# An output stage by weight rows first, with eight banks open, in a two-layer decoder trunk

## The chip, the cores and the metric

The kernel runs on one core of one Trainium2 chip. The metric is the device time of one execution in microseconds (us), as the median of several runs; lower is better. The engines are TensorE (PE, with its weight loads as PEld), VectorE (DVE), ScalarE (ACT), GpSimd (POOL) and SyncE (SP, which only issues transfers here). SyncE and ScalarE each have a DMA queue of their own: q1 in the profile is SyncE's, q10 ScalarE's.

## The reference

A trunk of two layers over 512 tokens of width 1024, all in float32. Every layer is FFN, token mixer, FFN; the mixer is retention in layer 0 and an S5 state space layer in layer 1. Each of the six sublayers is normalised and modulated by shift, scale and gate, which come from a vector c through `ada_w`. Cut to what matters here:

```python
c_act = jax.nn.silu(c)
for i in range(DEPTH):
    mods = jnp.split(c_act @ ada_w[i] + ada_b[i], N_MOD, axis=-1)
    sh1, sc1, g1, sh2, sc2, g2, sh3, sc3, g3 = mods
    h = modulate(rms_norm(x, norm_g[i, 0]), sh1, sc1)
    x = x + 0.5 * g1[:, None, :] * swiglu_ffn(h, ffn_w_in[i, 0], ffn_w_out[i, 0])
    h = modulate(rms_norm(x, norm_g[i, 1]), sh2, sc2)
    m = retention(...) if i % N_MIXERS == 0 else s5_layer(...)
    x = x + g2[:, None, :] * m
    h = modulate(rms_norm(x, norm_g[i, 2]), sh3, sc3)
    x = x + 0.5 * g3[:, None, :] * swiglu_ffn(h, ffn_w_in[i, 1], ffn_w_out[i, 1])
return rms_norm(x, final_g)
```

The S5 layer is a complex diagonal recurrence in 64 groups of 16 channels, then gelu and a gated linear unit of 1024 to 2 x 1024. The FFN's hidden width is 2816.

## The kernel before

The residual stream `x_sb` lies in SBUF with channels on the partitions: eight tiles of 128 channels by 512 tokens. Every large product is made of three matmuls: a weight and an activation are each split into a high part in TensorE's float32 format and a low rest, and low x high, high x low and high x high are summed (`mm3`, lines 1784 to 1786).

Weights come in chunks: up to eight blocks of 128 rows by 256 columns (1 MB), in two buffers `w_raw[0]` and `w_raw[1]`. For each chunk SyncE issues the load (line 321) once the chunk two before it is split, ScalarE makes `w_hi` in two halves (line 550, `split_hi`) once the weights have landed and PE has used the chunk before the last, VectorE makes `w_lo` in two halves (lines 966 and 971, `split_lo`), and PE runs the chunk. Each engine's order is the order of the program; a wait holds up all that stands behind it on that engine.

The FFN's output stage (`out_phase`) is the third FFN's (`f == 2`) part that matters. The gated tiles `g_hi` and `g_lo` hold 22 row blocks of 512 tokens, and the stage takes four pairs of output tiles one after the other, each through three chunks (`FFN_OUT = (8, 8, 6)` rows) into two PSUM banks. After a pair's last chunk VectorE adds the two tiles to `x_sb` (residual, line 1246), ScalarE squares them for the next norm (lines 666 and 670), VectorE sums the squares (line 991). For this FFN ScalarE also makes the mixer's input tile `u` from each finished tile, stores it to memory (`u_tile`, lines 633 and 637) and loads it back in another layout one pair later (`us_load`, line 644).

In the same stage the modulation of the next sublayers is computed. It takes four quarters of two halves; a half is two pieces of 512 KB (`ada_raw<-in_ada_w`, line 328) in two buffers, which SyncE loads and VectorE reduces against silu(c) (line 976). SyncE may load a piece once VectorE has used the piece two before it. SyncE's order for a pair is weights c0, weights c1, half, weights c2, half; VectorE's is the split of the next chunk and then, for c0 and c1, a half.

The mixer needs a table of 2 MB for each of its eight blocks (1.5 MB from `rec`, 0.5 MB from `lag_rec`). ScalarE's queue loads tables 0 and 1 in the middle of the output stage (`first_tables`, lines 660 and 661), into `h_hi` and `h_lo`, which are dead by then. Tables 2 to 5 (lines 859 and 860) go into `g_hi`'s place when the stage is over, tables 6 and 7 after the gelu of block 0. For each block PE makes the inputs of the scan (`states`, line 2188) and the part of the output inside a chunk (`chunk_outputs`, line 2200), VectorE runs the scan (line 1689 and its neighbours), PE adds the outputs from the states (`outputs`, line 2207), ScalarE takes the gelu (line 884), SyncE sends it to memory in one layout and back in another (lines 434 and 440), ScalarE and VectorE split it (`gelu_hi` at line 550, `gelu_lo` at line 1703), and PE runs it through the first chunks of the gated linear unit. `Y_USED` places the low half of output 0 on VectorE behind the scan of block 3.

Of the kernel before, what the change touches and what calls it, by code (L numbers as in the profile page):

```python
# [7 lines left out]
F32 = mybir.dt.float32  # L8
F32R = mybir.dt.float32r
# [4 lines left out]
P = 128  # L14
# [87 lines left out]
def build(nc, ins, out):  # L102
    pos_d = ins["positions"]
    ctx = ExitStack()
    with ctx:
# [69 lines left out]
        gelu_hi, gelu_lo = sb("gelu_hi", [P, KT, L], F32R, g_at + 4 * HB), sb("gelu_lo", [P, KT, L], F32R, pz_at)  # L175
# [8 lines left out]
        tb += [sb(f"tb{2 + k}", [P, REC], F32, g_at + k * HB) for k in range(4)]  # L184
# [132 lines left out]
        def _(sp):  # L317
# [12 lines left out]
            def ffn(f):  # L330
# [217 lines left out]
        def _(act):  # L548
# [125 lines left out]
            def out_phase(n0, chunks, pair0, final=False, begun=False, then=None, hop=False, early=None):  # L674
                m = len(chunks)
                def body(j, begun=False, early=None):
                    n = j * (2 * m) + n0
                    for dp in range(2):
                        for c in range(m):
# [12 lines left out]
                            if hop and c == 1 and j * 2 + dp:  # L692
                                for t in range(2):
                                    us_load(j * 4 + 2 * dp - 2 + t)
                        square(j * 2 + (pair0 + dp), j * 4 + 2 * dp, final_gain if final else None)
                        if hop:
                            if j * 2 + dp == 0:
                                act.wait_ge(scale_u, 1)
                            for t in range(2):
                                u_tile(j * 4 + 2 * dp + t)  # L700
                if final or begun or then or early:
                    for j in range(2):
                        body(j, begun and j == 0, early if j else None)
                        if then:
                            then(j)
                else:
                    with act.Fori(0, 2) as j:
                        body(j)

            def ffn(f, last=False):  # L710
# [51 lines left out]
                if f == 2:  # L762
                    act.wait_ge(c_row_in, 32)
                    nc.scalar.activation(csil[:], csil[:], ACT.Silu).then_inc(csil_done, 1)
                out_phase(n0 + 2 * FFN_PAIRS, FFN_OUT, OUT_PAIRS * (SUB[f] + 1), last,
                          then=first_tables if f == 2 else None, hop=f == 2,
# [84 lines left out]
            def s5():  # L851
                A = nc.scalar.activation
                def y_hi(b):
                    act.wait_ge(yt_in[b % 3], 16 * (b // 3 + 1))
                    copy(gelu_hi[:, b], y_in[b % 3]).then_inc(a5_hi, 1)

                def tables_in(bs):
                    for b in bs:
                        act.dma_start(tables[b][:, 0:R_MT], rec[b]).then_inc(tb_in[b], 16)
                        act.dma_start(tables[b][:, R_MT:REC], lag_rec[b]).then_inc(tb_in[b], 16)  # L860
# [95 lines left out]
        def _(dve):  # L956
# [284 lines left out]

            def residual(j, dp, t):

                st.wait()
                tile, bank = j * 4 + (2 * dp + t), 2 * dp + t
                V.scalar_tensor_tensor(out=x_sb[:, tile], in0=ps[:, bank], scalar=coef[:, tile:tile + 1],
                                       in1=x_sb[:, tile], op0=ALU.mult, op1=ALU.add
                                       ).then_inc((x_half, x_done)[t], 1)

            def out_phase(n0, chunks, pair0, last=False, ada=None, begun=False, early=None):  # L1250
# [25 lines left out]
                body(1, last, early=early)  # L1276

            def ffn(f, last=False):
# [54 lines left out]
                if f == 2:  # L1333
                    begin_hop()
                    dve.wait_ge(csil_done, 2)
                out_phase(n0 + 2 * FFN_PAIRS, FFN_OUT, OUT_PAIRS * (SUB[f] + 1), last, a_out,
# [333 lines left out]
            def s5():  # L1670
# [30 lines left out]
                def output_lo(b):  # L1701
                    dve.wait_ge(a5_hi, b + 1)
                    V.tensor_tensor(gelu_lo[:, b], y_in[b % 3], raw_f32(gelu_hi[:, b]), Sb).then_inc(a5_lo, 1)
# [77 lines left out]
        def _(pe):  # L1781
# [240 lines left out]

            def ffn(f):
# [28 lines left out]
                pe.wait_ge(g_lo_done, FFN_PAIRS * (f + 1))  # L2052
                out_phase(n0 + 2 * FFN_PAIRS, FFN_OUT, OUT_PAIRS * (SUB[f] + 1), g_hi, g_lo, a_out,
# [110 lines left out]
            def s5():  # L2164
# [46 lines left out]
                def first_glu(t):  # L2211
                    pe.wait_ge(a5_lo, t + 1)
                    for k, banks in enumerate((GLU_BANKS[0][0], GLU_BANKS[0][1])):
                        for c in range(2):
                            at = slice(c * P, (c + 1) * P)
                            m = mm3(ps[:, banks[c]], w_hi[k][:, t, at], w_lo[k][:, t, at], gelu_hi[:, t], gelu_lo[:, t],
# [191 lines left out]
```

## Time and profile before

| | |
|---|---|
| median of 3 runs | 2099.3 us (2098.71 to 2100.33) |
| the profiled execution's span, first to last instruction | 2097.0 us, 2.3 us under the median |
| PE busy | 2042.8 us (97%) |
| VectorE, ScalarE busy | 1156.3 us (55%), 602.9 us (29%) |
| moved by DMA | 314.89 MB, mean 150 GB/s |
| mean granted clock of TensorE | 0.995 |

The profiled execution's time is known by its span alone. Busy shares are means over stages with different limits. A matmul's own duration overlaps the next one's, so the distance of their starts is what counts. "[4.39 <-ACT gelu_hi L550]" behind a row is the idle time of that engine before it and what ended it. An engine name with a q is that engine's sequencer, which issues transfers. All times in rows are microseconds from the start of the span.

### The profile page before, as it was taken

The numbers are of one execution on the slowest core, as the hardware profiler recorded it, in microseconds if no ns is written. First come the engines' busy times: TensorE is split into PE (matmuls) and PEld (weight loads), VectorE is DVE, ScalarE is ACT, GpSimd is POOL, SyncE is SP. The second block draws the span as 40 slices with busy tenths as digits, with TensorE's granted clock in tenths as the row PEclk, the third lists the DMA queues.
The fourth block names the chain that finished last, engine by engine and source line by source line (L and its number), as shares of the span: only waits on it lengthen the run. The fifth ranks groups of instructions, "written<-read, shape, count | busy, mean of one in ns | idle before, by whom it ended". The sixth has DMA issues, their size and how long they took to land.

```text
span 2097.0 us, 26064 instructions
## 1 busy us (share of the span) xinstructions
PE 2042.8 (97%) x10343; PEld 1742.3 (83%) x10343; DVE 1156.3 (55%) x1653; ACT 602.9 (29%) x717; POOL 46.1 (2%) x55
## 2 busy tenths in 40 slices
PE   4999999999999999999999999999998999999998
PEld 3788888988888889888888988888887898888886
DVE  6677556655455436886544566654448664233322
ACT  2322222323323323222222322332332333222222
POOL 2000000000000000000000000000002000000000
PEclk9999999999999999999999999999999999999999
DMA  8465655433132143667545344545668323333221
GB/s 320 140 200 179 201 191 176 136 126 106 61 124 102 45 161 108 213 212 266 171 148 166 114 131 151 162 147 170 203 221 318 116 81 101 100 100 100 90 96 55
DMA packets 246574, 314.89 MB, mean 150 GB/s; under 512 B 31904, under 2 KB 219552, under 8 KB 244128
## 3 DMA queue, kind: packets, MB, share of 16 engines
q1 hardware_dynamic: 212432, 274.74, 39.9%
q10 hardware_dynamic: 34064, 39.07, 5.3%
q8 instruction: 54, 0.88, 0.2%
q14 instruction: 24, 0.20, 0.0%
HBM read 290.44 MB, written 27.53 MB: 152 GB/s over the span
## 4 chain that ended last, share of the span: by engine, by line
PE 60%; issue 32%; DVE 4%; DMA 2%; ACT 1%; POOL 0%; ACTq 0%; POOLq 0%; SPq 0%; DVEq 0%
PE ps L1784 14%; PE ps L1785 14%; PE ps L1786 14%; PE ps L1811 5%; PE ps L1812 5%; PE ps L1815 5%; DVE ada_first L976 1%; DMA sq<-y_dram 1%; PE ps L2070 1%; DMA csil<-in_c 0%; PE ps L2207 0%; DMA y_dram<-acc 0%; DMA tb<-s_lags 0%; PE ps L2061 0%; DVE w_lo L966 0%
## 5 line engine op out<-in xcount | busy, mean ns | idle before, releaser
L550 ACT ACTIVATE w_hi<-w_raw 128x1024 fp32r<-128x1024 f32 x352 | 345.9, 1029 | 350.3 <-PE ps L1786 241.0
L966 DVE TENSOR_TENSOR w_lo<-w_raw,w_hi 128x1024 fp32r<-128x1024 f32 x172 | 210.2, 1222 | 371.7 <-ACT w_hi L550 369.8
L1784 PE MATMUL ps<-g_hi,w_lo 128*128 128x512 f32 (+1 forms) x952 | 345.7, 363 | 0.0
L1786 PE MATMUL ps<-g_hi,w_hi 128*128 128x512 f32 (+1 forms) x952 | 344.9, 362 | 0.0
L1785 PE MATMUL ps<-g_lo,w_hi 128*128 128x512 f32 (+1 forms) x952 | 344.9, 362 | 0.0
L1784 PE MATMUL ps<-h_hi,w_lo 128*128 128x512 f32 x880 | 344.1, 391 | 0.3 <-DVE w_lo L966 0.3
L1786 PE MATMUL ps<-h_hi,w_hi 128*128 128x512 f32 x880 | 342.7, 389 | 0.0
L1785 PE MATMUL ps<-h_lo,w_hi 128*128 128x512 f32 x880 | 342.6, 389 | 0.0
L1811 PE MATMUL ps<-h_hi,w_lo 128*128 128x512 f32 x688 | 269.8, 392 | 2.0 <-DVE w_lo L966 2.0
L1812 PE MATMUL ps<-h_hi,w_hi 128*128 128x512 f32 x688 | 268.5, 390 | 0.0
L1815 PE MATMUL ps<-h_lo,w_hi 128*128 128x512 f32 x688 | 212.4, 390 | 0.0
L1784 PEld LDWEIGHTS ps<-g_hi,w_lo 128*128 128x128 f32 x952 | 179.7, 189 | 27.8
L1786 PEld LDWEIGHTS ps<-g_hi,w_hi 128*128 128x128 f32 x952 | 179.7, 189 | 27.8
L1785 PEld LDWEIGHTS ps<-g_lo,w_hi 128*128 128x128 f32 x952 | 179.7, 189 | 27.7
L971 DVE TENSOR_TENSOR w_lo<-w_raw,w_hi 128x1024 fp32r<-128x1024 f32 (+1 forms) x172 | 202.2, 1176 | 0.8 <-DVE acc L1078 0.3
L1786 PEld LDWEIGHTS ps<-h_hi,w_hi 128*128 128x128 f32 x880 | 165.2, 188 | 34.7
L1784 PEld LDWEIGHTS ps<-h_hi,w_lo 128*128 128x128 f32 x880 | 165.3, 188 | 34.2 <-issue 0.7
L1785 PEld LDWEIGHTS ps<-h_lo,w_hi 128*128 128x128 f32 x880 | 165.3, 188 | 33.2
L550 ACT ACTIVATE g_hi<-s_buf 128x1024 f32 (+1 forms) x48 | 50.9, 1060 | 408.5 <-DVE s_buf L1298 386.5
L976 DVE CUSTOM_DVE_ANT_0 ada_raw<-ada_raw,csil,par 128x1024 f32<-128x1024 f32 x128 | 159.5, 1280 | 11.8 <-DMA ada_raw<-in_ada_w 11.8
L1298 DVE TENSOR_TENSOR s_buf<-s_buf,ps 128x1024 f32<-128x1024 f32 x44 | 53.7, 1221 | 185.4 <-PE ps L1786 173.4
L1811 PEld LDWEIGHTS ps<-h_hi,w_lo 128*128 128x128 f32 x688 | 129.6, 188 | 29.1 <-DVE w_lo L966 2.4
(268 smaller groups left out, 2310.1 us busy)
## 6 DMA issues: line engine op xcount, KB each, us to landing
w_raw<-in_ffn_w_in SPq DMA_DIRECT2D x86, 1024.0 KB, 6.2
ada_raw<-in_ada_w SPq DMA_DIRECT2D x128, 512.0 KB, 4.6
w_raw<-in_ffn_w_out SPq DMA_DIRECT2D x32, 1024.0 KB, 6.7
w_raw<-in_ret_w_in SPq DMA_DIRECT2D x24, 1024.0 KB, 5.2
w_raw<-in_ffn_w_out SPq DMA_DIRECT2D x16, 768.0 KB, 4.5
tb<-s_rec ACTq DMA_DIRECT2D x8, 1536.0 KB, 12.5
w_raw<-in_ret_w_out SPq DMA_DIRECT2D x8, 1024.0 KB, 5.1
w_raw<-in_s_w_glu SPq DMA_DIRECT2D x8, 1024.0 KB, 6.2
```

The source lines that it names most:

```text
L550: copy = lambda o, i: nc.scalar.activation(o, i, ACT.Copy)
L966: V.tensor_tensor(w_lo[k % 2][:, 0:HALF, :], w_raw[k % 2][:, 0:HALF, :], raw_f32(w_hi[k % 2][:, 0:HALF, :]), ALU.subtract).then_inc(w_lo_h ...
L971: V.tensor_tensor(w_lo[k % 2][:, HALF:r, :], w_raw[k % 2][:, HALF:r, :], raw_f32(w_hi[k % 2][:, HALF:r, :]), ALU.subtract).then_inc(w_lo_d ...
L976: return V.tensor_tensor_reduce(out=raw, in0=raw, in1=csil[:], scale=1.0, scalar=par[:, at], op0=ALU.mult, op1=ALU.add, accum_out=mods[:, at])
L1298: V.tensor_tensor(s_buf[:], s_buf[:], ps[:, 2:4], ALU.mult).then_inc(prod_done, 1)
L1784: nc.tensor.matmul(o, wl, xh, start=start, stop=False)
L1785: nc.tensor.matmul(o, wh, xl, start=False, stop=False)
L1786: return nc.tensor.matmul(o, wh, xh, start=False, stop=stop)
L1811: nc.tensor.matmul(ps[:, bank + c], wl[c], h_hi[:, t], start=t == 0, stop=False)
L1812: nc.tensor.matmul(ps[:, bank + c], wh[c], h_hi[:, t], start=False, stop=False)
L1815: m = nc.tensor.matmul(ps[:, bank + c], wh[c], h_lo[:, t], start=False, stop=t == KT - 1)
L2070: m = nc.tensor.matmul(ps[:, 6, g * SK:(g + 1) * SK], ys[:, g, 0:SC, :].rearrange("p d k -> p (d k)"), xs[:, g, SC - 1], start=True, stop= ...
```

## The change

For the third FFN only, the output stage is run by weight rows first: chunk `at` of twelve takes rows `c = at // 4` and pair `o = at % 4`, so that all eight PSUM banks stay open and the first four chunks use up rows 0 to 7 of the gated tiles, the next four rows 8 to 15, and the last four (six rows each) finish the four pairs. ScalarE loads tables 0 and 1 at chunk 1, tables 2 and 3 at chunk 4 into the dead rows 0 to 7 of `g_hi` and `g_lo`, tables 4 and 5 at chunk 8 into rows 8 to 15. Residuals, squares, `u` tiles and their loads all come in the last four chunks. SyncE's order becomes, for the first eight chunks, weights and one half; then weights alone. At the mixer's start the loads of tables 2 to 5 are gone, the last two `u` loads come in their place, and tables 6 and 7 are loaded after the gelu of block 1. `gelu_hi` moves to other free places, in two parts. The order of work of the mixer's blocks stays.

```diff
-        gelu_hi, gelu_lo = sb("gelu_hi", [P, KT, L], F32R, g_at + 4 * HB), sb("gelu_lo", [P, KT, L], F32R, pz_at)
+        gelu_hi6, gelu_hi2 = sb("gelu_hi6", [P, 6, L], F32R, g_at + 2 * HB), sb("gelu_hi2", [P, 2, L], F32R, gl_at + 2 * HB)
+        assert g_at + 2 * HB + 6 * 4 * L <= gl_at
+        gelu_hi = [gelu_hi6[:, t] if t < 6 else gelu_hi2[:, t - 6] for t in range(KT)]
+        gelu_lo_all = sb("gelu_lo", [P, KT, L], F32R, pz_at)
+        gelu_lo = [gelu_lo_all[:, t] for t in range(KT)]
...
-        tb += [sb(f"tb{2 + k}", [P, REC], F32, g_at + k * HB) for k in range(4)]
+        tb += [sb(f"tb{2 + k}", [P, REC], F32, (g_at, gl_at)[k % 2] + k // 2 * HB) for k in range(4)]
...
+                if f == 2:
+                    for at in range(len(FFN_OUT) * OUT_PAIRS):
+                        c, o = at // OUT_PAIRS, at % OUT_PAIRS
+                        load(n0 + 2 * FFN_PAIRS + at, at, ffn_out[f][:, 8 * c:8 * c + FFN_OUT[c], o * CW:(o + 1) * CW])
+                        if at < 2 * OUT_PAIRS:
+                            load_ada(a_out + at // 2, *q_of(a_out + at // 2), at % 2)
+                    return
...
-            def first_tables(j):
-                if j == 0:
-                    act.wait_ge(tabs_out, 64)
-                    act.wait_ge(win_stored, 16 * KT)
-                    act.wait_ge(lag_stored, 16 * KT * SC)
-                    act.wait_ge(ys_stored, 16 * KT)
-                    for b in range(2):
-                        act.dma_start(tables[b][:, 0:R_MT], rec[b]).then_inc(tb_in[b], 16)
-                        act.dma_start(tables[b][:, R_MT:REC], lag_rec[b]).then_inc(tb_in[b], 16)
+            def tables_in(bs):
+                for b in bs:
+                    act.dma_start(tables[b][:, 0:R_MT], rec[b]).then_inc(tb_in[b], 16)
+                    act.dma_start(tables[b][:, R_MT:REC], lag_rec[b]).then_inc(tb_in[b], 16)
+
+            def first_tables():
+                act.wait_ge(tabs_out, 64)
+                act.wait_ge(win_stored, 16 * KT)
+                act.wait_ge(lag_stored, 16 * KT * SC)
+                act.wait_ge(ys_stored, 16 * KT)
+                tables_in(range(2))
...
+            def out_by_rows(n0, chunks, pair0):
+                for at in range(len(chunks) * OUT_PAIRS):
+                    c, o = at // OUT_PAIRS, at % OUT_PAIRS
+                    split_hi(n0 + at + 1, at + 1, chunks[(at + 1) // OUT_PAIRS % len(chunks)])
+                    if at == 1:
+                        first_tables()
+                    if at in (OUT_PAIRS, 2 * OUT_PAIRS):
+                        act.wait_ge(w_used, n0 + at + 1)
+                        tables_in((2 * c, 2 * c + 1))
+                    if c < len(chunks) - 1:
+                        continue
+                    if o:
+                        for t in range(2):
+                            us_load(2 * o - 2 + t)
+                    square(pair0 + o, 2 * o)
+                    if o == 0:
+                        act.wait_ge(scale_u, 1)
+                    for t in range(2):
+                        u_tile(2 * o + t)
...
-                for r in range(2):
-                    act.wait_ge(u_out[r], 16 * KT // 2)
-                tables_in(range(2, 6))
+                for t in range(KT - 2, KT):
+                    us_load(t)
...
-                    if b == 0:
+                    if b == 1:
                         act.wait_ge(w_lo_done, C_GLU + 3)
                         tables_in(range(6, KT))
-                    if b == 1:
-                        for t in range(KT - 2, KT):
-                            us_load(t)
...
+            def out_by_rows(n0, chunks, pair0, ada):
+                for at in range(len(chunks) * OUT_PAIRS):
+                    c, o = at // OUT_PAIRS, at % OUT_PAIRS
+                    split_lo(n0 + at + 1, at + 1, chunks[(at + 1) // OUT_PAIRS % len(chunks)])
+                    if at < 2 * OUT_PAIRS:
+                        ada_half(ada + at // 2, at % 2)
+                    if c < len(chunks) - 1:
+                        continue
+                    pair = pair0 + o
+                    dve.wait_ge(tile_done, pair - TILES_LESS[pair0 // OUT_PAIRS])
+                    residual_of(2 * o, 2 * o).then_inc(x_half, 1)
+                    add_square(pair, 0)
+                    dve.wait_ge(w_used, n0 + at + 2)
+                    residual_of(2 * o + 1, 2 * o + 1).then_inc(x_done, 1)
+                    if o < OUT_PAIRS - 1:
+                        add_square(pair, 1)
+                    sum_done()
...
+            def out_by_rows(n0, chunks, g_all):
+                pe.wait_ge(win_copied, KT)
+                pe.wait_ge(lag_copied, KT)
+                pe.wait_ge(skip_added, KT)
+                for c, r in enumerate(chunks):
+                    if c == len(chunks) - 1:
+                        pe.wait_ge(g_lo_done, g_all)
+                    for o in range(OUT_PAIRS):
+                        at = c * OUT_PAIRS + o
+                        if c == len(chunks) - 1:
+                            chunk_by_tile(n0 + at, at, g_hi, g_lo, 8 * c, r, 2 * o, False, tile_done)
+                        else:
+                            chunk(n0 + at, at, g_hi, g_lo, 8 * c, r, 2 * o, c == 0, False)
```

## Rows read from the trace of the kernel before

**Rows 1.** The page, busy time: us, share of the span, instructions.
```profile
PE 2042.8 (97%) x10343; PEld 1742.3 (83%) x10343; DVE 1156.3 (55%) x1653; ACT 602.9 (29%) x717; POOL 46.1 (2%) x55
```
**Rows 2.** Busy time by stretch; last three columns: clock, DMA share, GB/s.
```profile
1447.00:1567.00 120.00, 119.95 (x530) 99.02 (x528) 58.59 (x76) 35.74 (x39) 0.00 (x0) 1.00 0.63 213
...
1574.00:1620.00 46.00, 36.46 (x286) 34.74 (x284) 38.89 (x50) 8.51 (x15) 12.52 (x10) 0.96 0.84 326
1620.00:1662.00 42.00, 42.00 (x241) 36.81 (x242) 30.46 (x41) 12.52 (x17) 2.35 (x2) 1.00 0.48 142
```
**Rows 3.** PE's waits, 1570 to 1712: us in total, times, longest.
```profile
PE ps L2207 <- DVEq L1699: 5.4, 4, 2.8
...
PE ps L1784 <- DVE gelu_lo L1703: 1.5, 1, 1.5
```
**Rows 4.** Chain of waits, 1585.8 to 1622: start, us, what.
```profile
1588.28 8.19 DMA y_dram<-acc
...
1596.48 14.81 DMA sq<-y_dram
...
1619.98 2.00 PE ps L2207 x16
```
**Rows 5.** VectorE in order of time, 1606 to 1613.
```profile
1611.97 0.69 DVE L1703 TENSOR_TENSOR gelu_lo<-sq,gelu_hi 128x512 fp32r<-128x512 f32 x1 [4.39 <-ACT gelu_hi L550]
```
**Rows 6.** SyncE's issues at 1633 and 1615: KB, us to landing.
```profile
y_dram<-s_buf SPq DMA_DIRECT2D x1, 256.0 KB, 2.0
...
s_buf<-y_dram SPq DMA_DIRECT2D x1, 256.0 KB, 2.9
```
**Rows 7.** Busy time by stretch, columns as in rows 2.
```profile
1607.80:1611.20 3.40, 3.40 (x16) 3.28 (x16) 0.00 (x0) 0.00 (x0) 0.00 (x0) 0.50 0.54 175
```
**Rows 8.** VectorE in order of time, 1452 to 1465.
```profile
1452.76 1.22 DVE L971 TENSOR_TENSOR w_lo<-w_raw,w_hi 128x1024 fp32r<-128x1024 f32 x1
1453.90 1.28 DVE L976 CUSTOM_DVE_ANT_0 ada_raw<-ada_raw,csil,par 128x1024 f32<-128x1024 f32 x1
```
**Rows 9.** SyncE in order of time, 1436 to 1458.
```profile
1440.75 0.38 SPq L321 DMA_DIRECT2D w_raw<-in_ffn_w_out  x1
1455.38 1.53 SPq L328 DMA_DIRECT2D ada_raw<-in_ada_w  x2
1457.16 0.38 SPq L321 DMA_DIRECT2D w_raw<-in_ffn_w_out  x1
```
**Rows 10.** ScalarE in order of time, 1531 to 1544.
```profile
1532.00 2.01 ACT L550 ACTIVATE w_hi<-w_raw 128x1024 fp32r<-128x1024 f32 x2 [12.34 <-DMA w_raw<-in_ffn_w_out]
...
1538.39 0.63 ACT L670 ACTIVATE sq<-x_sb 128x512 f32<-128x512 f32 x1 [1.61 <-DVE x_sb L1246]
...
1542.33 2.01 ACT L550 ACTIVATE w_hi<-w_raw 128x1024 fp32r<-128x1024 f32 x2 [0.51 <-ACT s_buf L633]
```
**Rows 11.** VectorE in order of time, 1531 to 1540.
```profile
1533.10 1.22 DVE L966 TENSOR_TENSOR w_lo<-w_raw,w_hi 128x1024 fp32r<-128x1024 f32 x1 [3.66 <-ACT w_hi L550]
...
1535.37 0.75 DVE L1246 SCALAR_TENSOR_TENSOR x_sb<-ps,coef,x_sb 128x512 f32<-128x512 f32 x1
...
1537.61 0.75 DVE L1246 SCALAR_TENSOR_TENSOR x_sb<-ps,coef,x_sb 128x512 f32<-128x512 f32 x1
```
**Rows 12.** Weight loads issued at 1457.2, 1418.5 and 1520.9: KB, us to landing.
```profile
w_raw<-in_ffn_w_out SPq DMA_DIRECT2D x1, 1024.0 KB, 7.7
...
w_raw<-in_ffn_w_out SPq DMA_DIRECT2D x1, 1024.0 KB, 5.1
...
w_raw<-in_ffn_w_out SPq DMA_DIRECT2D x1, 1024.0 KB, 11.1
```
**Rows 13.** Busy time by stretch, columns as in rows 2.
```profile
1520.00:1524.00 4.00, 4.00 (x20) 3.30 (x19) 1.86 (x4) 0.00 (x0) 0.00 (x0) 1.00 0.96 402
```
**Rows 14.** DMA queues, 1520 to 1524: packets, MB, share of 16 engines.
```profile
q10 hardware_dynamic: 165, 1.35, 80.4%
q1 hardware_dynamic: 64, 0.26, 15.9%
```

More of the change, by code:

```diff
@@ L672, in square, with out_phase @@
                     then(tile + 1)
-            def out_phase(n0, chunks, pair0, final=False, begun=False, then=None, hop=False, early=None):
+            def out_by_rows(n0, chunks, pair0):
[17 more added lines that the diff above has]
+                        u_tile(2 * o + t)
+            def out_phase(n0, chunks, pair0, final=False, begun=False, early=None):
                 m = len(chunks)
@@ L691, in body @@
                                     final_copy(j * 4 + 2 * dp - 2 + t)
-                            if hop and c == 1 and j * 2 + dp:
-                                for t in range(2):
-                                    us_load(j * 4 + 2 * dp - 2 + t)
                         square(j * 2 + (pair0 + dp), j * 4 + 2 * dp, final_gain if final else None)
[L696 to L708, printed above, removed]
+                for j in range(2):
+                    body(j, begun and j == 0, early if j else None)
             def ffn(f, last=False):
@@ L764, in ffn @@
                     nc.scalar.activation(csil[:], csil[:], ACT.Silu).then_inc(csil_done, 1)
+                    out_by_rows(n0 + 2 * FFN_PAIRS, FFN_OUT, OUT_PAIRS * (SUB[f] + 1))
+                    return
                 out_phase(n0 + 2 * FFN_PAIRS, FFN_OUT, OUT_PAIRS * (SUB[f] + 1), last,
-                          then=first_tables if f == 2 else None, hop=f == 2,
                           early={0: (1, 3 * KT), 1: (3, 9 * KT)}.get(f))
@@ L854, in y_hi @@
                     act.wait_ge(yt_in[b % 3], 16 * (b // 3 + 1))
[L855 to L860, printed above, removed]
+                    copy(gelu_hi[b], y_in[b % 3]).then_inc(a5_hi, 1)
                 def split_hi_second(k):
@@ L1240, in set_coef, with residual_of @@
                 st(V.tensor_scalar(coef[:], mods[:, c:c + KT], factor, None, ALU.mult))
+            def residual_of(tile, bank):
+                st.wait()
+                return V.scalar_tensor_tensor(out=x_sb[:, tile], in0=ps[:, bank], scalar=coef[:, tile:tile + 1],
+                                              in1=x_sb[:, tile], op0=ALU.mult, op1=ALU.add)
             def residual(j, dp, t):
[L1244 to L1248, printed above, removed]
+                residual_of(j * 4 + (2 * dp + t), 2 * dp + t).then_inc((x_half, x_done)[t], 1)
             def out_phase(n0, chunks, pair0, last=False, ada=None, begun=False, early=None):
@@ L2225, in second_glu, with glu_chunk @@
                             m = mm3(ps[:, GLU_BANKS[1][k][c]], w2_hi[k][:, t, at], w2_lo[k][:, t, at],
-                                    gelu_hi[:, t], gelu_lo[:, t], t == 0, t == KT - 1)
+                                    gelu_hi[t], gelu_lo[t], t == 0, t == KT - 1)
                     return m
+                def glu_chunk(n, k, bank):
+                    pe.wait_ge(w_lo_half, n + 2)
+                    for t in range(KT):
+                        if t == HALF:
+                            pe.wait_ge(w_lo_done, n + 2)
+                        for c in range(2):
+                            at = slice(c * P, (c + 1) * P)
+                            m = mm3(ps[:, bank[c]], w_hi[k][:, t, at], w_lo[k][:, t, at], gelu_hi[t], gelu_lo[t],
+                                    t == 0, t == KT - 1)
+                    m.then_inc(w_used, 1)
                 def glu_tiles(k, ts, c, bank, cols):
@@ L2232, in glu_tiles @@
                     for t in ts:
[L2233 removed]
+                        yh, yl = (y[t].rearrange("p (i c) -> p i c", i=SC)[:, :, cs] for y in (gelu_hi, gelu_lo))
                         m = mm3(ps[:, bank, cols].rearrange("p (i c) -> p i c", i=SC), w_hi[k][:, t, at], w_lo[k][:, t, at],
@@ L2299, in s5 @@
                     for k in range(2):
-                        chunk(n + k, k, gelu_hi, gelu_lo, 0, 8, GLU_BANKS[dp % 2][k], True, True)
+                        glu_chunk(n + k, k, GLU_BANKS[dp % 2][k])
             for s in (w_used, o_turned):
```

10 lines of the change are left out of this document (7 added, 3 removed).

## The prediction

> **What bounds the kernel now.** The page comes first: TensorE (PE) is busy for 97% of the span [rows 1], so a change can gain only where PE waits, and loses wherever it makes PE wait. Then the busy time by stretch [rows 2]. In the output stage of the third FFN (1447 to 1567 us) PE works for all but 0.05 of 120 us; there is nothing to gain there. Its 528 matmuls in 120 us set the pace: 0.227 us each, so a chunk of eight weight rows (48 matmuls) lasts 10.9 us and one of six (36) 8.2 us. In the first part of the S5 mixer (1574 to 1620) PE is busy for 36.5 of 46 us: 9.5 us idle, the most that this change can win there. From 1620 to 1662 it is busy throughout. PE's waits say on whom [rows 3]: 5.4 us on VectorE's scan, 1.5 us on the low half of the first mixer output. The chain of waits [rows 4] shows what stands behind the second: while ScalarE's queue loads tables 2 to 7 (12 MB), the first mixer output takes 8.19 us to memory and 14.81 us back. VectorE, which runs one scan behind the other, stands still for 4.39 us for it [rows 5], and outputs of block 4 start at 1619.98.
>
> **What the change gives in the mixer.** Tables 2 to 5 are already there, and 6 and 7 are asked for one block later. The first output then goes out and back in about 2.0 + 2.9 us, as transfers of this size do without tables beside them [rows 6]; it is back near 1594, and the scan that needs it ends at 1607.6. VectorE's 4.39 us vanish. PE then has, between the outputs of block 3 (1607.7) and those of block 4, twelve matmuls (2.7 us) and two sets of sixteen table matmuls; with the outputs' own sixteen these are 5.4 us (2.0 each at most [rows 4], 1.8 estimated from start to start), so it is ready at 1615.8, or, if the clock again stands at half speed there as now [rows 7], near 1617.5. So 2.5 to 4.2 us come off 1619.98; I take 3.0. PE has no gap after that, so it stays a gain. Bounds: 0 if tables 6 and 7 now delay the second and third output as much, 4.4 if all of the stall goes. Moving the tiles and the two u loads costs nothing by itself: same operations, and ScalarE already waited for both u stores.
>
> **What it costs in the output stage.** PE's matmuls are the same 528. What changes is SyncE's program order. Before, three chunks' weights and two modulation halves (two pieces of 512 KB) alternate so that two weight loads stand ahead of a half. After, it is weights X, half X, weights X+1. A piece needs a buffer that VectorE's modulation of the half before has freed, and VectorE does that after splitting the next chunk. The present trace shows the step: VectorE splits chunk 1 (second half at 1452.76), modulates two pieces from 1453.90 [rows 8], SyncE issues the two pieces from 1455.38 and the next weights at 1457.16 [rows 9]. Now those weights are chunk 3, asked for two chunks ahead. After the change they are chunk 2: chunk 2 was loaded at 1440.75 and now waits behind the half until 1457.16. So each weight load waits for the split of the chunk before it, and the stage gets a loop.
>
> From the landing, ScalarE's split and VectorE's two low halves take 3.4 us until VectorE's next operation starts (1532.00 to 1535.37) [rows 10, 11]. Modulating the first piece and issuing the next one takes 1.5 us (1453.90 to 1455.38) [rows 8, 9], the weights are issued 1.8 us later (1457.16) and land 7.7 us after that, behind the megabyte of the two pieces [rows 12]. Sum 14.4 us a turn, against 10.9 us of PE. Each turn loses 3.5 us once the head start is used up. Bounds of the turn: 11.8 us if weights landed in 5.1 us, as with nothing ahead of them; 17.8 us if they took 11.1 us as beside tables [rows 12].
>
> Head start: chunk 2 lands at 1457.16 + 7.7 = 1464.8, its first half is split 2.4 us later (1467.2), and PE wants it at 1447 + 21.8 = 1468.8. No stall, 1.6 us left.
>
> Tables fall into this loop. ScalarE issues tables 0 and 1 (4.2 MB) after the split of chunk 2 (2.0 us [rows 10]), at 1466.9; the data flows from at most 2 us later, the time in which a small store is over [rows 6]. The two pieces and the weights of chunk 3 (2.1 MB) are issued from 1464.8 + 4.9 = 1469.7 on. Both share about 400 GB/s [rows 13]: 6.3 MB take 15.7 us, to about 1485. Which queue ends last matters: where both had work, ScalarE's moved 1.35 MB and SyncE's 0.26 MB [rows 14], so I let the weights land last, at 1485. Chunk 3 can start at 1487.4 and was due at 1479.7: 7.7 us lost. The turn was 20.2 us, 5.8 over a plain one. The Trainium skill (DMA: Bandwidth & Descriptors, Issuing engines are not separate DMA queues) has transfers of both queues run on the same 16 DMA engines and interleave; taken as equal halves, 2.1 MB at 200 GB/s would land near 1482, and each stall beside tables be 3 us shorter, 6 us in the whole sum. The trace has them share, but not in halves.
>
> Then: chunks 4 and 5, 3.5 us each. Tables 2 and 3 are issued after the split of chunk 5, in the same place of the loop: chunk 6 loses 3.5 + 5.8 = 9.3. Chunk 7, 3.5. Chunk 8 (768 KB, 0.7 us less) 2.8. Together 7.7 + 3.5 + 3.5 + 9.3 + 3.5 + 2.8 = 30.3 us. Chunks 9 to 11 have no halves in front and two loads ahead; the weights are no bound there.
>
> The end of the stage has a second chain. All four pairs of output tiles now finish within four chunks of 8.2 us, where before 30 us lay between them. ScalarE's work for a pair, with VectorE's in between (split, residual, square, residual, square, two u tiles with their stores), goes from the split at 1532.00 to the next at 1542.33 in the one pair of the present trace where a late split put it behind PE [rows 10]: 10.3 us, about 9.8 with a split of six rows. With T the start of chunk 8: its second tile ends at T + 8.2, its second square starts some 1.4 us later (0.8 from residual to square, 1537.61 to 1538.39 [rows 10, 11], and 0.6 allowed from PE to the residual), at T + 9.6, and the next split follows 3.9 us after a square (1538.39 to 1542.33), T + 13.5; two pairs on, T + 33.1; the last residual 5.6 us later (1532.00 to 1537.61 in rows 10 and 11), T + 38.7, where PE alone would allow T + 33.0. That is 5.7 us late for the mixer, which starts from this residual. Bounds: 0, if ScalarE reached each split early enough; 8, if the u stores stand behind tables 4 and 5 in its queue.
>
> **Sum.** 30.3 + 5.7 - 3.0 = 33.0 us on a span of 2097.0: 2130. The median of the runs shown is 2099.3, 2.3 above the span, so 2132.
>
> **Rivals.**
> (a) Faster. The loop does not bind: if weights landed within 4.2 us of their issue, a turn would be 10.9 us and PE never wait. The point from which it decides is that turn. For it: the DMA engines are only 63% busy in the stage [rows 2]. Against: even weights with nothing ahead took 5.1 us, with two pieces ahead 7.7 [rows 12]. With a mixer gain of 3 to 4.4: 2095 to 2096. Within 0.2% would need the loop to lose just about what the mixer gives.
> (b) Slower, but half as much: tables and weights overlap well and a turn is near 12 to 13 us (excess 1.5: about 5.7 + 1.5 + 1.5 + 7.3 + 1.5 + 0.8 = 18 us), the end costs 3, the mixer gives 4: 2099 + 17 = 2116. For it: while both queues were at work the sum was 402 GB/s [rows 13], so nothing is lost by mixing them. Against: the 7.7 us stand in a stretch without tables.
> (c) Slower still, without a mixer gain and with u stores and weights of chunks 10 and 11 behind tables 4 and 5: turns of 15.4 us for 14.4 in all six (36), 9 at the end, 0 in the mixer: 45, so 2144 to 2150. For it: 12 MB of tables must go through a stage that already moves 213 GB/s, and transfers of SyncE beside tables took 8 to 15 us [rows 4].
> (d) The clock. In the mixer PE's gaps were followed by a stretch with granted clock 0.50, which is 1.2 GHz [rows 7]. If it fell at each gap for as long as there (3.4 us), a chunk would last 10.9 + 1.7 = 12.6, still inside a turn of 14.4, so it costs 1.7 us once, at chunk 8, and is in (c)'s price. If it stayed low, chunks would last 21.8 and five of them lose 7.4 more: 2169. Against: the mean of 0.96 over 1574 to 1620 [rows 2] is that one stretch (half of 3.4 us in 46), though PE sat idle for 9.5 us of them. The Trainium skill (TensorE: Matmul & The Clock Gate, Part 1) has the gate half the rate after idle stretches and give it back under work; by its rule the first price holds.
>
> **How the numbers follow.** Forecast (the loop at about 14 us, 2122 to 2140): 0.62. (b) 0.16, (c) 0.13, (d) low throughout 0.02, (a) 0.05, level 0.02. Predicted 2132. The range runs from (b)'s lower half, where a turn of 11.8 us gives 14.7 + 4 - 4.4 = +14, to (c)'s: 2113 to 2150. A measurement of this kernel tells about 0.2% (4 us) from no change: faster 0.05, same 0.02, slower 0.93.
>
> **What the profile after would show.** PE waits on the low halves of weights (L966's counterpart) in the output stage, in sum 25 to 35 us, the longest at chunks 3 and 6; ScalarE's splits there wait for w_raw's landing, not for PE; SyncE's weight loads right behind pairs of ada pieces, some 14 us apart; the granted clock below 1 in the stage; from chunk 8 on ScalarE's idle near nothing. In the mixer VectorE's 4.39 us before the first low half are gone, and the distance from the last residual to the outputs of block 4 shrinks by about 3 us. Wrong it would be if weight loads land well before the split asks for them, or if modulations turn out not to stand between two loads.

## The result, and the profile after

The changed kernel takes 2132.8 us in the median (2130.59 to 2135.76, 4 runs); the kernel before took 2099.0 beside it (2097.84 to 2100.33). The ratio is 1.0163 [1.0149, 1.0178]: 33.8 us slower, for 2132 forecast. The profiled execution is the 2135.76 one, 3.0 us above its median, with a span of 2133.5, so its span is 36.4 us above that of before.

First the page's busy times, then the busy time by stretch: the output stage up to chunk 8, its last four chunks, the mixer's first part, two stretches around long PE waits, and one in the mixer. The last three columns are clock, DMA share and GB/s.

```profile
PE 2053.7 (96%) x10343; PEld 1748.8 (82%) x10343; DVE 1155.2 (54%) x1653; ACT 603.2 (28%) x717; POOL 46.3 (2%) x55
```
```profile
1447.80:1562.70 114.90, 92.06 (x385) 73.94 (x383) 37.45 (x49) 17.95 (x19) 0.00 (x0) 0.94 0.58 206
1562.70:1603.10 40.40, 34.80 (x144) 28.07 (x144) 20.57 (x27) 17.79 (x21) 0.00 (x0) 0.96 0.83 273
...
1617.00:1645.00 28.00, 22.23 (x177) 21.54 (x176) 26.13 (x33) 5.47 (x8) 7.84 (x6) 0.93 0.41 148
1644.70:1651.50 6.80, 6.04 (x22) 5.55 (x23) 6.31 (x9) 1.86 (x3) 2.33 (x2) 0.50 0.62 216
1484.20:1491.00 6.80, 3.15 (x7) 2.48 (x8) 4.43 (x5) 2.00 (x2) 0.00 (x0) 0.50 0.01 3
```

TensorE has the same 10343 matmuls and is 10.9 us busier: matmuls at the lower clock (0.50 is 1.2 GHz) take longer. The stage that had 0.05 us of PE idle time [rows 2] now has 22.8 in its first eight chunks and 5.6 in the last four. PE's waits from 1440 to 1617 say on whom (us in total, times, longest):

```profile
PE ps L1815 <- DVE w_lo L977: 23.9, 7, 7.3
PE ps L1959 <- DVEq L1006: 4.8, 1, 4.8
```

The first row is the wait for the low half of a chunk's weights: 22.9 us at the starts of chunks 3 to 8 and 1.0 at chunk 11. The second stands behind the stage: the sum of squares for the next norm comes 4.8 us after PE has finished. The chain of waits from 1500 to 1550 shows one turn of what makes the first (start, us, what):

```profile
1506.28 8.15 DMA w_raw<-in_ffn_w_out
...
1514.46 1.06 ACT w_hi L561
...
1515.55 1.22 DVE w_lo L977
1516.77 1.14 DVE w_lo L982
1517.91 1.20 DVE ada_raw L987
...
1519.11 1.20 DVE ada_raw L987
...
1520.35 0.33 SPq L332
...
1520.72 11.66 DMA w_raw<-in_ffn_w_out
```

No matmul stands in it. Weights land, ScalarE and VectorE split them, VectorE modulates the two pieces, SyncE issues the next two pieces and only then the next weights: 14.44 us from one issue of weights to the next, of which the weights' own transfer is 8.15. The last row is the turn with tables 2 and 3 in it (issued at 1514.46): 11.66 us. ScalarE sees the same loop, its splits waiting for the landing and not for PE:

```profile
1485.48 2.00 ACT L561 ACTIVATE w_hi<-w_raw 128x1024 fp32r<-128x1024 f32 x2 [17.64 <-DMA w_raw<-in_ffn_w_out]
1500.02 2.00 ACT L561 ACTIVATE w_hi<-w_raw 128x1024 fp32r<-128x1024 f32 x2 [12.53 <-DMA w_raw<-in_ffn_w_out]
```

At the end of the stage ScalarE's waits are short. One pair's work, from the split of chunk 10 to that of chunk 11, in order of time:

```profile
1577.51 1.58 ACT L561 ACTIVATE w_hi<-w_raw 128x1024 fp32r<-128x1024 f32 x2 [0.51 <-DMA w_raw<-in_ffn_w_out]
...
1581.54 0.63 ACT L679 ACTIVATE sq<-x_sb 128x512 f32<-128x512 f32 x1 [2.45 <-DVE x_sb L1255]
1583.78 0.63 ACT L683 ACTIVATE sq<-x_sb 128x512 f32<-128x512 f32 x1 [1.61 <-DVE x_sb L1255]
1584.32 1.23 ACT L644 ACTIVATE s_buf<-x_sb,scale 128x512 f32<-128x512 f32 x1
...
1586.00 1.22 ACT L644 ACTIVATE s_buf<-x_sb,scale 128x512 f32<-128x512 f32 x1 [0.45 <-ACT s_buf L644]
...
1587.73 1.06 ACT L561 ACTIVATE w_hi<-w_raw 128x1024 fp32r<-128x1024 f32 x1 [0.51 <-ACT s_buf L644]
```

The chunk's split stands behind two squares, two `u` tiles and their stores: 10.2 us from split to split, for 8.2 us of PE. In the mixer the low half of the first output follows VectorE's other work at once, where it had 4.39 us of waiting ahead of it [rows 5], and that output goes out and back (issues of 1624 to 1628: KB, us) as fast as foreseen:

```profile
1645.50 0.69 DVE L1734 TENSOR_TENSOR gelu_lo<-sq,gelu_hi 128x512 fp32r<-128x512 f32 x1
```
```profile
y_dram<-acc SPq DMA_DIRECT2D x1, 256.0 KB, 2.0
sq<-y_dram SPq DMA_DIRECT2D x1, 256.0 KB, 2.8
```

For the comparisons below, each profiled execution is cut at four starts: the stage's first matmul, the last residual, the mixer's first scan, and the last FFN's first matmul. From there to the end all took 377.1 us.

| kernel | stage (matmul to residual) | norm (residual to scan) | mixer (scan to last FFN) | span |
|---|---|---|---|---|
| before | 119.88 | 12.21 | 140.71 | 2097.0 |
| after | 155.38 | 13.84 | 139.38 | 2133.5 |
| weights first | 126.44 | 14.17 | 138.18 | 2101.5 |
| half before split | 126.93 | 14.30 | 138.15 | 2102.0 |
| no tables | 145.60 | 14.11 | 136.55 | 2118.9 |
| late u | 154.68 | 14.16 | 138.01 | 2129.9 |
| end without tables | 125.34 | 14.16 | 139.45 | 2102.9 |
| u between | 119.88 | 13.05 | 136.55 | 2093.0 |
| mixer's side | 119.88 | 13.64 | 138.17 | 2093.8 |
| mixer alone | 119.88 | 12.87 | 142.59 | 2098.9 |

The 36.4 us are 35.5 in the stage, 1.6 in the norm, 1.3 gained in the mixer, and 0.7 from before the stage. What comes before the stage varies by itself: its first matmul starts between 1444.9 and 1447.8 us in these executions, and 2.2 us earlier in mixer's side, which is the kernel before up to there, than in the kernel before. So spans are compared here by their stretches.

### The profile page after: what moved, and what is told of

The parts are those of the page before. It is cut to its first block, busy times and chain, and to the rows that moved or that the text cites. A ratio compares the mean times of both kernels' runs of the same rounds, so it can differ in the third digit from the quotient of the medians.

```text
span 2133.5 us, 25956 instructions
## 1 busy us (share of the span) xinstructions
PE 2053.7 (96%) x10343; PEld 1748.8 (82%) x10343; DVE 1155.2 (54%) x1653; ACT 603.2 (28%) x717; POOL 46.3 (2%) x55
## 4 chain that ended last, share of the span: by engine, by line
PE 55%; issue 32%; DVE 7%; DMA 4%; ACT 2%; POOL 0%; ACTq 0%; SPq 0%; POOLq 0%; DVEq 0%
PE ps L1815 12%; PE ps L1817 12%; PE ps L1816 12%; PE ps L1842 5%; PE ps L1846 5%; PE ps L1843 5%; DMA w_raw<-in_ffn_w_out 3%; DVE w_lo L977 1%; DVE ada_first L987 1%; DVE ada_raw L987 1%; ACT w_hi L561 1%; DVE w_lo L982 1%; PE ps L2118 1%; PE ps L2255 1%; DMA csil<-in_c 0%
## 5 line engine op out<-in xcount | busy, mean ns | idle before, releaser
L1815 PE MATMUL ps<-g_hi,w_lo 128*128 128x512 f32 (+1 forms) x952 | 348.9, 366 | 23.9 <-DVE w_lo L977 23.9
```

What stands on the lines that cost most here:

```text
L1815: nc.tensor.matmul(o, wl, xh, start=start, stop=False)
```

## The experiments

**Weights first.** The changed kernel, SyncE's order alone turned round, so that two loads of weights stand ahead of each half:

```diff
-                        if at < 2 * OUT_PAIRS:
-                            load_ada(a_out + at // 2, *q_of(a_out + at // 2), at % 2)
+                        if 0 < at <= 2 * OUT_PAIRS:
+                            load_ada(a_out + (at - 1) // 2, *q_of(a_out + (at - 1) // 2), (at - 1) % 2)
```

> The changed kernel with one edit: SyncE loads each weight chunk of the stage before the modulation half that now stands ahead of it, so each weight load is asked for one chunk earlier; same bytes, same tables, same order on the other engines. If the loop through SyncE's order is the cause: PE's waits on split weights at chunks 3 to 8 (22.9 us in the changed kernel) fall to under 3 us, the late end (about 7 us) stays, the mixer gives nothing: 2104 to 2109 us. If the bytes are the cause (tables, modulation pieces and weights together too much for the DMA engines): the waits stay near 20 us and the time at 2122 us or above.

2104.5 us (2102.06 to 2105.9, 9 runs), ratio 1.0027 [1.0017, 1.0037]. PE's waits, same stretch as above:

```profile
PE ps L1959 <- DVEq L1006: 4.7, 1, 4.7
PE ps L1815 <- DVE w_lo L977: 1.7, 1, 1.7
```

28.2 us of the 33.8 are gone by the order of two issues on one queue; matmuls, bytes, tables and their places are the same. Up to chunk 8 no chunk waits any more: they start 10.88 us apart. What stays is the wait at the end. (The 1.7 us are one wait, at the last chunk.)

**Half before split.** The same loop cut at another link. SyncE's order is that of the changed kernel; VectorE alone does the half of a step ahead of the next split:

```diff
-                    split_lo(n0 + at + 1, at + 1, chunks[(at + 1) // OUT_PAIRS % len(chunks)])
                     if at < 2 * OUT_PAIRS:
                         ada_half(ada + at // 2, at % 2)
+                    split_lo(n0 + at + 1, at + 1, chunks[(at + 1) // OUT_PAIRS % len(chunks)])
```

> The changed kernel with VectorE's order alone turned round: the half of the wide row of step n stands ahead of the split of step n+1. SyncE's order stays, with the half's pieces ahead of the weights. Theory A (a loop: SyncE's load of the half waits for VectorE's half of the step before, which stands behind a split that waits for the weights queued behind that load): the loop is open, the stalls at chunk starts go, 2103 to 2110 us. Theory B (the weights are late because they stand behind 1 MB of pieces in the queue): the order on VectorE changes nothing, 2125 us or more.

2105.2 us (2104.16 to 2105.85, 6 runs), ratio 1.0033 [1.0021, 1.0045]. VectorE in order of time:

```profile
1457.71 1.28 DVE L987 CUSTOM_DVE_ANT_0 ada_raw<-ada_raw,csil,par 128x1024 f32<-128x1024 f32 x1 [1.67 <-DMA ada_raw<-in_ada_w]
...
1462.72 1.23 DVE L977 TENSOR_TENSOR w_lo<-w_raw,w_hi 128x1024 fp32r<-128x1024 f32 x1 [3.72 <-ACT w_hi L561]
```

Here the modulation no longer waits for the split, and weights queued behind a megabyte of pieces are in time; of the waits for a low half one is left, at the last chunk:

```profile
PE ps L1815 <- DVE w_lo L977: 2.2, 1, 2.2
```

So the rival, that the pieces ahead in the queue make the weights late, falls: it was the ring of waits through three engines.

**No tables.** The changed kernel with tables 0 and 1 moved to chunk 8 and tables 2 to 5 left out, for the price of a bare turn:

```diff
-        tables = [*tb, sb("tb6", [P, REC], F32, w_raw_at), tb[0]]
+        tables = [tb[0], *[tb[1]] * 5, sb("tb6", [P, REC], F32, w_raw_at), tb[0]]
...
-                    if at == 1:
+                    if at == 2 * OUT_PAIRS:
                         first_tables()
-                    if at in (OUT_PAIRS, 2 * OUT_PAIRS):
-                        act.wait_ge(w_used, n0 + at + 1)
-                        tables_in((2 * c, 2 * c + 1))
+                        for b in range(2, 6):
+                            act.sem_inc(tb_in[b], 32)
```

> The changed kernel without table transfers in the first eight chunks: tables 0 and 1 are loaded at chunk 8, tables 2 to 5 not at all (blocks 2 to 5 read table 1 in their place, so their part of the result is not computed). Loop through SyncE's order: a turn stays 14.0 to 14.6 us without any table, six times 3.4 us less the head start: chunk 8 starts 17 to 20 us late instead of 28, time 2119 to 2125 us. Bytes: without 8 MB of tables in chunks 1 to 8 the waits are gone, under 5 us are left, time below 2110 us.

2123.5 us (2121.2 to 2125.64, 4 runs), ratio 1.0121 [1.0104, 1.0138]. PE's waits, 1440 to 1617:

```profile
PE ps L1814 <- DVE w_lo L976: 15.5, 8, 3.5
PE ps L1958 <- DVEq L1005: 4.8, 1, 4.8
```

The loop turns without any table beside it, from chunk start to chunk start in 14.19, 14.70, 14.39, 13.93 and 13.86 us (chunks 3 to 8). The stage is 9.8 us shorter than with the tables (145.60 for 155.38), so of its 35.5 us of loss 26 are there without tables in the loop.

**End without tables.** Weights first, and tables 4 and 5, which are asked for at chunk 8, left out (blocks 4 and 5 read block 1's):

```diff
-                    if at in (OUT_PAIRS, 2 * OUT_PAIRS):
+                    if at == OUT_PAIRS:
...
+                        for b in (4, 5):
+                            act.sem_inc(tb_in[b], 32)
```

> The kernel with the weights' load issued ahead of the half of the wide row, without the tables of blocks 4 and 5 (blocks 4 and 5 read block 1's table, so their outputs are not the reference's); nothing else moves. Theory A (ScalarE's chain for each pair is the late end): the last residual still ends 38 to 39 us after the first matmul of chunk 8, and the time is within 1.5 us of the kernel with these tables, 2103 to 2105.5 us. Theory B (the tables delay the u tiles' stores and with them the end): about 34 us after it, 2099 to 2100.5 us.

2103.3 us (2101.37 to 2105.32, 11 runs), ratio 1.0022 [1.0013, 1.0031]. The stage lasts 125.3 us, 1.1 less than with them and 5.5 more than before. But for that 1.1 us the late end is not the tables'.

**Late u.** The changed kernel with the `u` tiles of a pair made one pair later, ahead of that pair's first square; their loads back come one pair later still, and the last pair's tiles behind the last square:

```diff
                     if o:
                         for t in range(2):
-                            us_load(2 * o - 2 + t)
+                            u_tile(2 * o - 2 + t)
                     square(pair0 + o, 2 * o)
...
-                    for t in range(2):
-                        u_tile(2 * o + t)
+                for t in range(KT - 4, KT - 2):
+                    us_load(t)
+                for t in range(KT - 2, KT):
+                    u_tile(t)
```

> The changed kernel with one edit on ScalarE: the two u tiles of a pair and the loads back are made one chunk later, behind the next split, so that in the last four chunks a split no longer waits for u tiles. If the chain of ScalarE and VectorE per pair (9.8 us against 8.2 of PE) makes the end late: the last residual comes 5 to 7 us earlier after chunk 8's start and the time is 2126 to 2129 us. If the end is late for the u stores behind tables 4 and 5, or for the clock: less than 2 us change, 2131 us or above.

2131.3 us (2130.16 to 2132.19, 4 runs), ratio 1.0153 [1.0136, 1.0170]: 1.5 us instead of the 4 to 7 expected, and the last residual 1.3 us earlier after the start of chunk 8 instead of 5 to 7. By its own expectation this spoke for the stores behind tables 4 and 5, or for the clock; end without tables speaks against the stores, and weights first, whose chunk 8 runs at the full clock and whose stage is still 6.6 us longer than before, against the clock. The rows show another reason. ScalarE in order of time:

```profile
1576.59 1.58 ACT L561 ACTIVATE w_hi<-w_raw 128x1024 fp32r<-128x1024 f32 x2 [3.86 <-DMA w_raw<-in_ffn_w_out]
1578.08 1.23 ACT L644 ACTIVATE s_buf<-x_sb,scale 128x512 f32<-128x512 f32 x1
...
1579.76 1.21 ACT L644 ACTIVATE s_buf<-x_sb,scale 128x512 f32<-128x512 f32 x1 [0.45 <-ACT s_buf L644]
...
1581.48 0.63 ACT L679 ACTIVATE sq<-x_sb 128x512 f32<-128x512 f32 x1 [0.51 <-ACT s_buf L644]
```

The tiles no longer hold up a split, but now a square, and behind it the residual of the pair's second tile. They had only changed places within the chain. The split of chunk 10 now waits for weights beside tables 4 and 5.

**U between.** Weights first, and the previous pair's two tiles put one ahead of each square, where ScalarE would wait for a residual anyway; their loads come one pair later (`square` calls one ahead of its first square, the other ahead of its second):

```diff
-                    square(pair0 + o, 2 * o)
...
-                    for t in range(2):
-                        u_tile(2 * o + t)
+                    square(pair0 + o, 2 * o, ahead=[lambda: u_tile(2 * o - 2), lambda: u_tile(2 * o - 1)] if o else None)
```

> The kernel with the weights' load issued ahead of the half of the wide row, with one more edit: ScalarE makes the two u tiles of a pair one pair later, one ahead of the first and one ahead of the second square of that pair, and their loads back come one pair later too. Theory A (the late end is ScalarE's chain of square, square, u tile, u tile for each pair): the 6.6 us from the end of the output stage fall to 1.5 or less, and with the 2 to 4 us of the mixer's side the kernel takes 2095 to 2099 us. Theory B (the late end is the tables of blocks 4 and 5 in front of the u tiles' stores and loads): the late end stays, 2102 us or more.

2095.1 us (2092.8 to 2098.37, 11 runs), ratio to before 0.9981 [0.9972, 0.9990]: 3.7 us faster than the kernel before. ScalarE in order of time:

```profile
1542.54 0.63 ACT L687 ACTIVATE sq<-x_sb 128x512 f32<-128x512 f32 x1 [3.45 <-DVE x_sb L1261]
1543.08 1.57 ACT L561 ACTIVATE w_hi<-w_raw 128x1024 fp32r<-128x1024 f32 x2
1544.55 1.24 ACT L644 ACTIVATE s_buf<-x_sb,scale 128x512 f32<-128x512 f32 x1
...
1546.68 0.63 ACT L681 ACTIVATE sq<-x_sb 128x512 f32<-128x512 f32 x1 [0.89 <-DVE x_sb L1261]
```

The split follows the square at once, and each tile fills a wait. The stage is back at 119.88 us, with all tables still loaded in it. With the run without tables 4 and 5 this settles the late end: it was ScalarE's chain, not the transfers. With both repairs the change costs nothing in the stage, and what it gains comes in the mixer.

**Mixer alone, and mixer's side.** Both are the kernel before with the mixer's half of the change; blocks 2 to 5 read block 1's table. In the first the loads of `u` tiles 6 and 7 stayed behind tables 6 and 7.

```diff
-                tables_in(range(2, 6))
+                for b in range(2, 6):
+                    act.sem_inc(tb_in[b], 32)
...
-                    if b == 0:
+                    if b == 1:
                         act.wait_ge(w_lo_done, C_GLU + 3)
                         tables_in(range(6, KT))
```

> The kernel before with only the mixer's side of the change: no loads of tables 2 to 5 at the mixer's start (blocks 2 to 5 read table 1 in their place, so their part of the result is not computed), tables 6 and 7 after the gelu of block 1. By the prediction's step the first output is back early, VectorE's 4.39 us are gone and 2.5 to 4.2 us come off: 2095 to 2097 us. The rival, read from the changed kernel's trace: PE itself becomes the bound after the outputs of block 3, with its clock at half there, and only about 1.3 us come off: 2097.5 to 2098.5 us.

2099.7 us (2097.08 to 2101.35, 10 runs), ratio 1.0002 [0.9993, 1.0012]. It fitted neither theory, through a wait that the edit itself had made (PE's waits, 1567 to 1712):

```profile
PE ps L2188 <- POOL moving L530: 5.0, 3, 4.3
```

In the second they are issued at the mixer's start, as in the change:

```diff
-                for r in range(2):
-                    act.wait_ge(u_out[r], 16 * KT // 2)
...
+                for t in range(KT - 2, KT):
+                    us_load(t)
...
-                    if b == 1:
-                        for t in range(KT - 2, KT):
-                            us_load(t)
```

> The kernel before with the mixer's side of the change alone, cleanly this time: the tables of blocks 2 to 5 are not loaded anywhere (blocks 2 to 5 read block 1's table, so their outputs are not the reference's), ScalarE no longer queues them at the start of the mixer, the loads of u tiles 6 and 7 are issued there instead, and tables 6 and 7 follow the second gelu. The output stage is that of the kernel before, so the mixer starts as it does there. Theory A (the prediction's step): VectorE's 4.4 us wait and the slow first transfer of y go, and the stretch from the last residual to the gates gets 2.5 to 4.2 us shorter, 2095 to 2097 us. Theory B (TensorE, not the transfer, sets the time there once the wait is gone): about 1.3 us, 2097.5 to 2098.5 us.

2095.3 us (2093.52 to 2097.98, 11 runs), ratio 0.9985 [0.9976, 0.9994]: 3.5 us off, the interval 1.3 to 5.0. In its profiled execution the mixer is 2.5 us shorter, and two stretches run at the lower clock, the first in the norm, the second at the outputs of block 3 (columns as above):

```profile
1566.90:1573.70 6.80, 6.80 (x22) 5.74 (x23) 3.38 (x8) 4.62 (x6) 2.16 (x6) 0.50 0.55 144
1607.90:1611.30 3.40, 3.40 (x15) 3.11 (x14) 3.16 (x5) 1.23 (x2) 2.21 (x2) 0.50 0.31 101
```

The median lies within the prediction's step, and the 1.3 us of theory B at the interval's edge, but the run does not decide between them. In its profiled execution the norm is 1.4 us longer, so the two stretches together gain 1.1; the other 2.2 us of the difference of the spans lie ahead of the stage, where nothing was changed.

## Why the prediction was right, point by point

**The loop** [rows 8, 9] is right in place and size. A plain turn was to take 14.4 us; measured from chunk start to chunk start, chunks 3 to 4, 4 to 5, 6 to 7 and 7 to 8 took 14.54, 14.44, 14.11 and 13.87. The first stall came at chunk 3, as the head start said: 7.3 us for 7.7. The longest waits were at chunks 3 and 6 (7.3 and 6.8 us), as said; their sum, 23.9, is just under the 25 to 35 named. Weights behind two pieces took 7.5 to 8.4 us against the 7.7 of [rows 12].

**Tables in the loop.** Chunk 6 came 17.94 us after chunk 5, not 20.2. I had the tables issued after the split of the chunk before, 2.0 us long; ScalarE's queue issued them at its start:

```profile
1514.46 1.06 ACT L561 ACTIVATE w_hi<-w_raw 128x1024 fp32r<-128x1024 f32 x1 [12.44 <-DMA w_raw<-in_ffn_w_out]
1514.46 0.33 ACTq L666 DMA_DIRECT2D tb<-s_rec  x1
```

With 2.0 us less the forecast turn is 18.2. Tables 0 and 1 went out as early (1465.96), and yet that turn took 19.66 between landings; what took the longer there is open. The weights did land last, 2.7 and 3.4 us behind the tables (1482.8 and 1529.0), but the reason given for it misread [rows 14]. SyncE's pieces had been issued at 1519.11 and none of their bytes moved before 1522, so half of that window shows a start and not a sharing. From 1523 to 1527 of the kernel before, with both queues moving, SyncE's had the larger part (packets, MB, share):

```profile
q1 hardware_dynamic: 250, 0.94, 57.6%
q10 hardware_dynamic: 249, 0.71, 43.9%
```

That is not far from halves. The Trainium skill's interleaved queues (DMA: Bandwidth & Descriptors, Issuing engines are not separate DMA queues), taken as equal halves, give an estimate of 17.2 us for such a turn. That is nearer to the 17.94 of chunk 6 than the 20.2 on record, and too short for the 19.66. In all, chunk 8 is 27.9 us late (against chunks of 10.88) for the 30.3 forecast: the term was 2.4 too large, almost all of it in chunk 6.

**The late end** was 7.6 us for 5.7: 40.4 us from the start of chunk 8 to the last residual, where u between, whose chunks never wait, has 32.8. The chain is the one named, and end without tables and u between show it. Two pieces were missing: chunk 8 ran at the lower clock for 3.4 us after its wait (1.2 us by the second square), and a split-to-split turn was 10.2 and 9.8 us, not 9.8 twice.

**The mixer** is the term that missed: 3.0 forecast, and 0.3 lost in this profile, 1.3 gained in the mixer and 1.6 lost in the norm ahead of it. The mechanism held: the stall of [rows 5] is gone, and from then on TensorE itself sets when the outputs of block 4 start. From the outputs of block 3 to those of block 4 (12.3 us before) the prediction worked out 8.1 us (1607.7 to 1615.8), or 9.8 with the clock at half for 3.4 us as in [rows 7]. The changed kernel and u between, whose mixers are the same, took 11.0 and 8.2:

```profile
1645.46 3.68 PE L2255 MATMUL ps<-moving,tb 128*128 128x128 f32 x16 [2.83 <-DVEq L1730]
...
1656.46 1.95 PE L2255 MATMUL ps<-moving,tb 128*128 128x128 f32 x16
```
```profile
1607.76 2.00 PE L2261 MATMUL ps<-moving,tb 128*128 128x128 f32 x16 [2.59 <-DVEq L1736]
...
1615.93 1.95 PE L2261 MATMUL ps<-moving,tb 128*128 128x128 f32 x16
```

Leaving out mixer alone, whose edit made a wait of its own, the profiles with the mixer's side of the change sort themselves by how long the granted clock stood at 0.50 in a stretch that begins within a microsecond of the outputs of block 3:

| at 0.50 | profiles | outputs of block 3 to block 4 | mixer's gain |
|---|---|---|---|
| not at all | no tables, u between | 8.2 | 4.2 |
| 3.4 us | weights first, half before split, late u, mixer's side | 9.6 to 9.8 | 2.5 to 2.7 |
| 6.8 us | after, end without tables | 11.0 to 11.1 | 1.3 |

So the two sizes of the prediction are both there, and the changed kernel's profile shows a third that it had not allowed: 6.8 us at half (1644.7 to 1651.5) where it had 3.4. This is an ordering of profiles as they fell; no run set the clock, and why it stands low for longer in some is open. That a mixer gained 1.3 and not 2.5 us is therefore read from the profiles, not shown by an edit.

Not in the sum at all was the norm, where the clock is low too. In the kernel before it stood at 0.50 there for 3.4 us, in the changed kernel for 6.8 (1603.7 to 1610.5):

```profile
1570.30:1573.70 3.40, 3.40 (x11) 2.50 (x10) 1.84 (x5) 2.89 (x4) 1.71 (x6) 0.50 0.68 154
```

The norms of the table go with the length of that stretch: 12.2 to 13.1 us with 3.4 us, 13.6 to 14.1 with 6.8, 14.2 to 14.3 with 10.2 (part of it ahead of the norm). The 4.8 us wait ahead of the norm is not needed for it: mixer's side, where TensorE waits there for no more than 0.3 us at a time, has 6.8 us as well. Tables 6 and 7 now slow the second output (8.5 us out, 6.7 back), and TensorE does not wait for it.

**The sum.** 27.9 + 7.6 + 0.3 and 0.7 from ahead of the stage make the span's 36.4, but for rounding; in medians it is 33.8, the forecast 33.0. That these agree so closely is in part luck: chunk 6 was too dear by 2.4 us, the end too cheap by 1.9 and the mixer with the norm by 3.3, and the profiled execution, in which these were measured, lies 3.0 above its median.

**The rivals.** (a) fell with a turn of 14 us where it needed 10.9; (b) needed 12 to 13; (c) needed turns of 15.4 and `u` stores and weights behind tables 4 and 5, which were worth 1.1 us, though its other terms came nearer than I allowed: no gain behind the stage, and 7.6 us at the end for its 9. Of (d) the short form is what happened, with stretches of 3.4 or 6.8 us, and not at each gap: in the stage the clock fell with the waits of 7.29, 6.77 and 2.69 us (chunks 3, 6 and 8) and stayed full through those of 1.84, 3.24 and 1.05. At the first of them the trace agrees with the Trainium skill (TensorE: Matmul & The Clock Gate, Part 1): the clock fell while PE waited (0.50 from 1484.2, with PE idle until 1487.85) and was full again at 1491.0, within the same chunk.

## What to carry to other kernels

When a loop is reordered, follow each load on its queue back to what it waits for: weights that stand one place further back on SyncE came to wait for a modulation that waits for the split of the chunk before, and a prefetch of two chunks became one. Either link cut (SyncE's order or VectorE's) gave back all 28 us with the same bytes moved, so look for the ring before bytes or bandwidth. And when work that was spread over a stage is drawn together at its end, count one pair's work on each engine against PE's time for it (10.2 us against 8.2 here), and put what nobody needs soon into the waits, one piece each, not in front of them all together.

## What was not expected of the hardware

In three windows in which both queues move data, they share the DMA engines by packets, about one for one, and not by bytes. In the kernel before, from 1523 to 1527, SyncE's queue had 250 packets and ScalarE's 249, for 0.94 and 0.71 MB; in the changed kernel from 1523 to 1527 (packets, MB, share)

```profile
q10 hardware_dynamic: 155, 1.09, 64.4%
q1 hardware_dynamic: 155, 0.57, 34.8%
```

and in the kernel before from 1602 to 1606, when the first mixer output comes back beside tables 6 and 7:

```profile
q10 hardware_dynamic: 201, 1.58, 94.8%
q1 hardware_dynamic: 202, 0.05, 5.8%
```

So the bytes that a queue gets there go by the size of its packets beside the other's. The 14.81 us of [rows 4], in which that last window lies, fit this; [rows 14], which begins before SyncE's bytes do, could not show it.

And a wait can cost more than its length. From the first matmul to chunk 8, PE was idle for 22.8 us of the 27.9 that were lost. Of the other 5.1, most are matmuls at 0.50: PE worked for 3.15 us of 1484.2 to 1491.0, where the clock was down before PE went on at 1487.85, and for 4.03 us of 1532.0 to 1538.8, also at 0.50; half of that, 3.6 us, is the price of the clock.

And the same stretch of program gained between 1.3 and 4.2 us in the mixer, with the clock at half for 6.8 us of it or not at all, so what one profile shows of such a gain can be 2.9 us from what another shows.
